# Layer 0's state-space scan: chunks of 128 with carried states in place of whole-length decay matrices

### What is the reference?

```python
def step(s, xs):
    qc, kc, vc, ac = xs                      # C, B, x * dt, log decay of a chunk of 128
    cum = jnp.cumsum(ac.astype(F32), axis=1)
    cum_h = cum.transpose(0, 2, 1)
    decay = jnp.exp(jnp.where(lower, cum_h[..., :, None] - cum_h[..., None, :], -jnp.inf))
    scores = jnp.einsum("bihd,bjhd->bhij", qc, kc) * decay
    y = (jnp.einsum("bhij,bjhe->bihe", scores, vc)
         + jnp.einsum("bihd,bhde->bihe", qc * jnp.exp(cum)[..., None], s))
    total = cum[:, -1]
    w_in = jnp.exp(total[:, None, :] - cum)
    s_new = s * jnp.exp(total)[..., None, None] + jnp.einsum("bjhd,bjhe->bhde", kc * w_in[..., None], vc)
    return s_new, y
```

### Which lines change?

The scan is made in chunks of 128 tokens (one context, four latent), for four heads of a group at once. Running sums are made within each chunk, for both directions on 64 partitions (8 forward and 8 backward sums, each with its high and low part). `by_head` spreads a chunk's sums over four heads. The exponents of a 128 x 128 block for four heads are three fp32r matmuls of 512 columns added in one bank: sums of the row, minus sums of the column, and a mask of -2^100 beyond the triangle (`exponents`). ScalarE makes one exponential of 512 columns, VectorE one product with C.B (kept only on the diagonal). States of both directions stand stacked on 128 partitions: `local_states` makes each chunk's own, `step` carries them from chunk to chunk, and `outputs` adds one product with them to two products with the decayed blocks. x times dt is made by GpSimd. The skip and the gate are applied per chunk (`y_in`) inside the loop. C is laid on both halves of the partitions by VectorE during attention; GpSimd makes masks and selectors there. Modulation panels use three slots instead of two. Copies of x, B and C.B out of PSUM go from VectorE to ScalarE. The splits of attention's output stand at the last four items of the loop.

The core of the diff (declarations of tiles and semaphores, and the removed loops, which the kernel above shows, are left out; the parts stand in the order of orders and slots, SP, PE, ScalarE, VectorE, GpSimd):

```diff
+        X_ORDER = (1, 4, 2, 3, 0)
+        chunks = [(t, g) for t in range(TT) for g in range(2)]
+        e_of = lambda u, d: four(nbuf[(2 * u + d) % 4][:, 0:4 * P])
+        LOCAL = (None, mix[:, 1, :], mix[:, 2, :], mix[:, 0, :], mix[:, 1, :])
+        ADA_SLOTS = (ada_raw[0], raw[0], raw[1])
+        ADA_AFTER = [1 + (u in (1, 2, 3, 5)) for u in range(2 * TT)]
...
 for n in range(8, ADA_JOBS):
-    s = n % 2
-    if n < 10:
-        eng.wait_ge(S[f"w_lo{s}"], 4)
-    else:
-        eng.wait_ge(S["ada_used"], n - 1)
-    load(raw[s][:, :].rearrange("p (k n) -> p k n", n=W), kpn(w_ada)[:, :, n * W:n * W + W], f"raw_in{s}")
+    k = (n - 8) % 3
+    if n >= 11:
+        eng.wait_ge(S["ada_used"], n - 2)
+    elif k:
+        eng.wait_ge(S[f"w_lo{k - 1}"], 4)
+    dst = ADA_SLOTS[k][:, :].rearrange("p (k n) -> p k n", n=W)
+    load(dst, kpn(w_ada)[:, :, n * W:n * W + W], f"raw_in{k - 1}" if k else "ada_in0")
 sp.skip("ada_used", ADA_JOBS - 8)
-eng.wait_ge(S["ada_used"], sp.now("ada_used"))
 for j in range(2):
     s = slot()
+    eng.wait_ge(S["ada_used"], ADA_JOBS - 2 + j)
     dst = raw[s][:, :].rearrange("p (i n) -> p i n", n=2 * W)
...
+eng.wait_ge(S["arep_ready"], pe.next("arep_ready"))
 for t in range(TT):
...
+    for d, tri in enumerate((upto, onward)):
+        last = mm(accf[0:64, tok(t)], a_rep[:, t, d, :], tri[:, :], start=(d == 0), stop=(d == 1))
+last.then_inc(S["cumT_made"], pe.up("cumT_made"))
+for d, tri in enumerate((onward, upto)):
+    last = mm(mix[:, 0, d * TT * NH:(d + 1) * TT * NH], tri[:, :], a_tok[:, :, d * NH:(d + 1) * NH], start=True, stop=True)
+last.then_inc(S["csum_made"], pe.up("csum_made"))
 eng.wait_ge(S["conv_ready"], pe.next("conv_ready"))
 for t in range(TT):
...
+    last = eng.transpose(mixf[:, 512 + t * P:512 + (t + 1) * P], conv[:, ST, pad(t)], ident[:, :])
+last.then_inc(S["bt_made"], pe.up("bt_made"))
...
+for n, t in enumerate(X_ORDER):
+    if n >= 2:
+        eng.wait_ge(S["xt_read"], n - 1)
     for j in range(ST):
+        last = eng.transpose(acc[:, 2 + n % 2, j * P:(j + 1) * P], conv[:, j, pad(t)], ident[:, :])
     last.then_inc(S["xt_made"], pe.up("xt_made"))
...
+jobs = iter(range(8, ADA_JOBS))
+ada_next = lambda: (lambda n: ada_job(0, n, n > 8))(next(jobs))
+ada_next()
+eng.wait_ge(S["c2_ready"], 1)
+def ecum_of(n):
+    t, g = X_ORDER[n // 2], n % 2
+    eng.wait_ge(S["r_ready"], n // 2 + 1)
+    if n >= 2:
+        eng.wait_ge(S["ecum_ready"], n - 1)
+    ins = mm(acc[:, n % 2, :], sel_wide[0:64, g, :], R_of(t), start=True, stop=True)
+    ins.then_inc(S["ecum_made"], pe.up("ecum_made"))
+def local_states(s):
+    eng.wait_ge(S["xw_ready"], 2 * s)
+    for g in range(2):
+        for d in range(2):
+            t = 0 if s == 4 else (s, TT - s)[d]
+            last = mm(LOCAL[s][HD * d:HD * d + HD, g * 4 * HD:(g + 1) * 4 * HD], b_tok[:, t, g * HD:(g + 1) * HD],
+                      xw[:, (s - 1) % 2, d, g * 4 * HD:(g + 1) * 4 * HD], start=True, stop=True)
+    last.then_inc(S["loc_made"], pe.up("loc_made"))
+for n in range(4):
+    ecum_of(n)
+eng.wait_ge(S["g_read"], 2)
+local_states(1)
+for n in range(4, 8):
+    ecum_of(n)
+local_states(2)
+eng.wait_ge(S["wst_arg"], 1)
+local_states(3)
 eng.wait_ge(S["xt_read"], TT)
...
+c_dot_b(0, [acc[:, 2 + g, 0:P] for g in range(2)]).then_inc(S["g_made"], pe.up("g_made"))
+ada_next()
+eng.wait_ge(S["z_ready"], 1)
+local_states(4)
+eng.wait_ge(S["r_ready"], TT)
+eng.wait_ge(S["ecum_ready"], 8)
+eng.wait_ge(S["g_read"], 4)
+def exponents(u):
+    t, g = chunks[u]
+    if u >= 2:
+        eng.wait_ge(S["e_ready"], 2 * u - 2)
+    for d in range(2):
+        out, dg = acc[:, (2 * u + d) % 4, :], 2 * d + g
+        mm(out, sel_dg[0:64, dg:dg + 1].broadcast_to([64, P]), R_of(t), start=True, stop=False)
+        mm(out, cumx[:, tok(t)], sel_of[0:64, dg, :].unsqueeze(2).broadcast_to([64, 4, P]), start=False, stop=False)
+        ins = mm(out, ident_r[:, :], mask_r[:, d, :].unsqueeze(1).broadcast_to([P, 4, P]), start=False, stop=True)
+        ins.then_inc(S["arg_made"], pe.up("arg_made"))
+def outputs(u):
+    t, g = chunks[u]
+    if g == 0:
+        eng.wait_ge(S["xd_ready"], 2 * t + 2)
+        if t == 0:
+            eng.wait_ge(S["s_out_ready"], 1)
+        else:
+            eng.wait_ge(S["z_ready"], 3)
+        if t >= 2:
+            eng.wait_ge(S["y_read"], t - 1)
+    eng.wait_ge(S["m_ready"], 2 * u + 2)
+    if t:
+        eng.wait_ge(S["ce_ready"], 2 * (t - 1) + g + 1)
+    for j in (2 * g, 2 * g + 1):
+        out = [mix[HD * b:HD * b + HD, 1 + t % 2, j * P:(j + 1) * P] for b in range(2)]
+        col = [slice((2 * j + b) * HD, (2 * j + b + 1) * HD) for b in range(2)]
         for d in range(2):
...
+            for b in range(2):
+                last = mm(out[b], xd[d][:, t, col[b]], e_of(u, d)[:, 2 * (j % 2) + b, :],
+                          start=(d == 0), stop=(d == 1 and t == 0))
+        if t:
+            for b in range(2):
+                last = mm(out[b], S_all[:, t - 1, col[b]], four(ecum[:, t - 1, g, :])[:, 2 * (j % 2) + b, :],
+                          start=False, stop=True)
+    last.then_inc(S["y_made"], pe.up("y_made"))
+exponents(0)
+for u in range(2 * TT):
+    if u + 1 < 2 * TT:
+        exponents(u + 1)
+    ada_next()
+    outputs(u)
+    if ADA_AFTER[u] > 1:
+        ada_next()
 ada_turn(0, ADA_JOBS - 1)
...
+eng.wait_ge(S["cumT_made"], ac.next("cumT_made"))
+act(cumx[:, :], accf[0:64, 0:N], ACT.Copy).then_inc(S["cumT_hi"], ac.up("cumT_hi"))
+def x_in(n):
+    eng.wait_ge(S["xt_made"], n + 1)
+    ins = act(x_tok[:, X_ORDER[n], :], acc[:, 2 + n % 2, :], ACT.Copy)
+    ins.then_inc(S["xt_read"], ac.up("xt_read"))
+x_in(0)
+eng.wait_ge(S["bt_made"], ac.next("bt_made"))
+ins = act(b_tok[:, :, :].rearrange("p t c -> p (t c)"), mixf[:, 512:512 + N], ACT.Copy)
+ins.then_inc(S["bt_read"], ac.up("bt_read"))
+x_in(1)
 eng.wait_ge(S["wst_arg"], ac.next("wst_arg"))
...
+act(wst[:, :, :, :], wst[:, :, :, :], ACT.Exp).then_inc(S["wst_exp"], ac.up("wst_exp"))
+for n in range(2, TT):
+    x_in(n)
+eng.wait_ge(S["g_made"], 1)
+for g in range(2):
+    ins = act(G[:, g, 1:, :], mix[:, 1 + g, :].rearrange("p (t n) -> p t n", t=LT), ACT.Copy)
+    ins.then_inc(S["g_read"], ac.up("g_read"))
+ada_rows()
+eng.wait_ge(S["kv_gone"], 1)
+for n in range(8):
+    eng.wait_ge(S["ecum_made"], n + 1)
+    ins = act(ecum[:, X_ORDER[n // 2] - 1, n % 2, :], acc[:, n % 2, :], ACT.Exp)
+    ins.then_inc(S["ecum_ready"], ac.up("ecum_ready"))
+eng.wait_ge(S["g_made"], 2)
+for g in range(2):
+    ins = act(G[:, g, 0, :], acc[:, 2 + g, 0:P], ACT.Copy)
+    ins.then_inc(S["g_read"], ac.up("g_read"))
+ada_rows()
 for s in range(2):
...
+    ac.skip(f"raw_in{s}", 32 * 5)
+for u in range(2 * TT):
+    for d in range(2):
+        eng.wait_ge(S["arg_made"], 2 * u + d + 1)
+        if u >= 2:
+            eng.wait_ge(S["y_made"], u - 1)
+        ins = act(e_of(u, d), four(acc[:, (2 * u + d) % 4, :]), ACT.Exp)
+        ins.then_inc(S["e_ready"], ac.up("e_ready"))
+    for _ in range(ADA_AFTER[u]):
+        ada_rows()
+    if u >= 6:
+        if u == 6:
+            eng.wait_ge(S["xd_ready"], 2 * TT)
+            eng.wait_ge(S["xw_ready"], 8)
+        act(h_hi[:, u - 6, :], attT[:, u - 6, :], ACT.Copy).then_inc(S["h_hi"], ac.up("h_hi"))
 split_hi()
...
 split_hi()
...
+    if p == 2:
+        eng.wait_ge(S["conv_ready"], v.next("conv_ready"))
+    if 2 <= p < 6:
+        g, b = divmod(p - 2, 2)
+        eng.tensor_copy(C2[HD * b:HD * b + HD, g, :], conv[HD * g:HD * g + HD, ST + 1, LAT])
+eng.wait_ge(S["csum_made"], v.next("csum_made"))
+by_dir = lambda a: a.rearrange("p t (d h) -> p d t h", d=2)
+for d in range(2):
+    ins = tt(wst[:, d, :, :], mix[:, 0, d * TT * NH:(d + 1) * TT * NH].rearrange("p (t h) -> p t h", t=TT),
+             a_tok[:, :, d * NH:(d + 1) * NH], ALU.subtract)
+ins.then_inc(S["wst_arg"], v.up("wst_arg"))
+eng.wait_ge(S["cumT_hi"], v.next("cumT_hi"))
+tt(cumx[32:64, :], accf[32:64, 0:N], cumx[32:64, :].bitcast(f32), ALU.subtract).then_inc(S["dve"], v.up("dve"))
 eng.wait_ge(S[v.last], v.ended())
...
+def by_head(n):
+    t = X_ORDER[n]
+    ins = tt(four(R_of(t)), cumx[:, tok(t)].bitcast(f32).unsqueeze(1).broadcast_to([64, 4, P]),
+             sel4[0:64, :].unsqueeze(2).broadcast_to([64, 4, P]), ALU.mult)
+    ins.then_inc(S["r_ready"], v.up("r_ready"))
+def weighted(s):
+    if s >= 3:
+        eng.wait_ge(S["loc_made"], s - 2)
+    for d in range(2):
+        t = 0 if s == 4 else (s, TT - s)[d]
+        eng.wait_ge(S["xt_read"], X_ORDER.index(t) + 1)
+        ins = tt(heads(xw[:, (s - 1) % 2, d, :]), heads(x_tok[:, t, :]),
+                 wdt[:, d, t, :].unsqueeze(2).broadcast_to([P, NH, HD]), ALU.mult)
+        ins.then_inc(S["xw_ready"], v.up("xw_ready"))
+def step(s):
+    eng.wait_ge(S["loc_made"], s)
+    eng.wait_ge(S["ecum_ready"], 4 if s == 1 else 8)
+    for d, t, t_ in ((0, s, s + 1), (1, TT - s, LT - s)):
+        half = slice(HD * d, HD * d + HD)
+        i = (P - 1, 0)[d]
```

(73 more changed lines are left out.)

282 lines of the change are left out of this document (83 added, 199 removed).

### Where does the old version spend its time?

One profiled execution on the slowest core, in us unless ns is written; L12 is line 12 of the kernel. 1 busy time (PEld: TensorE's weight loads), 2 busy tenths in 40 slices (PEclk: granted clock), 3 DMA queues, 4 the chain that ended last, 5 costly groups with the idle time before them and its releaser, 6 DMA issues.

```text
span 2175.8 us, 32014 instructions
## 1 busy us (share of the span) xinstructions
PE 2050.3 (94%) x13251; PEld 1842.8 (85%) x13251; DVE 1040.6 (48%) x1677; ACT 538.9 (25%) x719; POOL 53.6 (2%) x100
## 2 busy tenths in 40 slices
PE   5999988798999999998999999999998999999997
PEld 3997865488999999998859859869768999999997
DVE  5276548786225224326527337327438325324335
ACT  2325413313221221122313212212212321221221
POOL 0001200000000000000000000000000000000000
PEclk8899979898999999999999999999998999999998
DMA  8220014433443343332312212213202222222211
GB/s 256 83 80 1 2 38 157 122 96 117 120 131 97 116 154 97 97 106 88 106 39 87 78 39 91 74 39 106 77 21 78 59 77 75 74 67 76 78 58 49
DMA packets 213538, 185.30 MB, mean 85 GB/s; under 512 B 10866, under 2 KB 198706, under 8 KB 213426
## 3 DMA queue, kind: packets, MB, share of 16 engines
q1 hardware_dynamic: 209504, 172.27, 25.7%
q0 software_dynamic: 3616, 11.29, 1.6%
q10 hardware_dynamic: 305, 0.10, 0.0%
HBM read 176.42 MB, written 7.21 MB: 84 GB/s over the span
## 4 chain that ended last, share of the span: by engine, by line
PE 86%; DVE 9%; ACT 2%; issue 1%; DMA 0%; POOL 0%; DVEq 0%; SPq 0%; ACTq 0%
PE acc L524 60%; PE acc L870 4%; PE acc L896 3%; PE acc L911 3%; PE acc L550 2%; PE acc L710 2%; PE mix L579 2%; PE acc L537 2%; PE mix L887 1%; PE acc L774 1%; PE mix L680 1%; PE mix L870 1%; PE acc L699 1%; PE mix L594 1%; DVE h_lo L1356 1%
## 5 line engine op out<-in xcount | busy, mean ns | idle before, releaser
L524 PE MATMUL acc<-h_hi,w_hi 128*128 128x320 f32 x2144 | 495.6, 312 | 25.5 <-DVE h_lo L1356 6.3
L524 PE MATMUL acc<-h_lo,w_hi 128*128 128x320 f32 x2144 | 490.3, 310 | 0.0
L524 PE MATMUL acc<-h_hi,w_lo 128*128 128x320 f32 x2144 | 490.0, 310 | 0.0
L524 PEld LDWEIGHTS acc<-h_hi,w_hi 128*128 128x128 f32 x2144 | 358.1, 189 | 41.4 <-issue 33.9
L968 ACT ACTIVATE w_hi<-raw 128x2048 fp32r<-128x2048 f32 x112 | 214.3, 1914 | 694.9 <-PE acc L524 638.9
L1284 DVE TENSOR_TENSOR w_lo<-raw,w_hi 128x2048 fp32r<-128x2048 f32 x112 | 256.7, 2292 | 251.1 <-ACT w_hi L968 247.2
L524 PEld LDWEIGHTS acc<-h_lo,w_hi 128*128 128x128 f32 x2144 | 360.2, 189 | 0.0
L524 PEld LDWEIGHTS acc<-h_hi,w_lo 128*128 128x128 f32 x2144 | 360.2, 189 | 0.0
L1690 DVE TENSOR_TENSOR gu<-silu_g,acc 128x640 f32<-128x640 f32 x44 | 36.1, 821 | 416.6 <-PE acc L524 407.8
L1378 DVE SCALAR_TENSOR_TENSOR xT<-acc,mod,xT 128x128 f32<-128x128 f32 (+2 forms) x288 | 109.0, 434 | 137.2 <-PE acc L524 135.2
L524 PE MATMUL acc<-gu_hi,w_hi 128*128 128x320 f32 x704 | 160.7, 309 | 0.7 <-DVE gu_lo L1699 0.7
(11 more groups left out here) (289 smaller groups left out, 2380.8 us busy)
## 6 DMA issues: line engine op xcount, KB each, us to landing
raw<-in_l_w_in_dram SPq DMA_DIRECT2D x64, 512.0 KB, 4.4
ada_raw<-in_l_w_ada_dram SPq DMA_DIRECT2D x52, 512.0 KB, 4.5
raw<-in_l_w_gate_dram SPq DMA_DIRECT2D x44, 512.0 KB, 4.1
raw<-in_l_w_up_dram SPq DMA_DIRECT2D x44, 512.0 KB, 5.4
raw<-in_l_w_ada_dram SPq DMA_DIRECT2D x34, 512.0 KB, 4.6
raw<-in_l_w_down_dram SPq DMA_DIRECT2D x32, 512.0 KB, 4.5
raw<-in_l_w_out_dram SPq DMA_DIRECT2D x24, 512.0 KB, 4.7
raw<-in_l_w_down_dram SPq DMA_DIRECT2D x16, 384.0 KB, 3.8
```

What stands on the lines that cost most here:

```text
L524: last = mm(acc[:, 2 * r + b, 0:HALF], w[:, k * cols + col:k * cols + col + P], x[:, k, b * HALF:(b + 1) * HALF], start=(k == 0 and n == 0 ...
```

### How fast was the old version?

| what | value |
|---|---|
| median of 3 runs | 2177.48 us (2177.27 to 2179.65) |
| the profiled execution's own time | 2177.39 us |
| its span, first to last instruction | 2175.8 us |
| PE busy | 2050.3 us (94%) |
| PEld busy | 1842.8 us (85%) |
| DVE busy | 1040.6 us (48%) |
| ACT busy | 538.9 us (25%) |
| POOL busy | 53.6 us (2%) |
| mean granted TensorE clock | 0.964 of full speed |
| chain that ended last, by engine | PE 86%, DVE 9%, ACT 2%, issue 1% |

### What did the forecast say?

No engine alone bounds the scan: engines take turns head by head. Preamble 31, loop 46.5 + 3 + 2, gap 3 make 86 us for 151 (-65); projection -4, attention +2: 2177.4 - 65 - 4 + 2 = 2110 us, range 2098 to 2140.

### Faster or slower?

Faster: a run takes 2.5% less time than it did.

The changed kernel took 2123.67 us (median of 4 runs, 2115.85 to 2124.65) beside 2177.38 us for the kernel before: ratio 0.9746, 95% interval 0.9731 to 0.9761. That is inside the range (2098 to 2140) and faster, as forecast, but 13.7 us above the 2110 us named as likeliest.

A forecast was written before the change was run, and what follows sets the result against it.

The forecast's parts named there:

- low-clock: Rival: handovers leave PE idle, so the loop runs at 1.2 GHz, 88 us instead of 46.5; kernel 2156 us; chance 0.09.
- no-overlap: Rival: the loop's items are not overlapped, 151 us instead of 51 for the loop; kernel 2210 us; chance 0.04.
- the one of fp32 speed: Rival: fp32r matmuls with spread operands cost 0.90 us instead of 0.23, some 68 add 45 us; kernel 2155; chance 0.04.
- The loop's sum: Ten-item loop, PE after the first output: exponents 11.0, outputs 14.6, modulation jobs 20.9, together 46.5 us, before handovers and panel waits.
- The handovers (3): In the loop: handovers between engines of 0.3 us at each of ten items, adding 3 us.
- panels (2): In the loop: waits for modulation panels' transfers, between nothing and 12 us, taken as 2 us.
- panel rival: Rival: modulation panels set the loop's pace, 13 x 4.5 = 58.5 us; kernel 2121 us; chance 0.12.
- The preamble: Sums, transposes, B.C and carried states before the loop: between VectorE's 27 us and PE's 36 at half clock, taken as 31.
- a rival of 0.10: In the preamble: GpSimd's products double VectorE's products of two SBUF operands, adding 6.8 us; kernel 2117 us; chance 0.10.
- The prediction's own sign of being wrong: Wrong if PE waits for masked products every item, VectorE's 512-column products exceed 0.8 us beside GpSimd, or jobs await transfers.
- later the exponents keep it busy: In the preamble: PE idles in the first half, then exponents occupy it; given for taking 31 us between 27 and 36.
- The gap of 3 us: Between loop and output projection: VectorE takes y in and splits attention's tile and a panel, half covered by PE; 3 us.

The follow-up runs named there:

- the first profile: Profiled execution among the first four runs of the changed kernel, unaltered: 2115.85 us, where the median was 2123.67 us.
- experiment 1: The changed kernel run again with no edit: 2127.21 us, ratio 0.9777 to the kernel before; its profiled run took 2126.11 us.
- experiment 2: Changed kernel, with GpSimd's eight products for chunks 1 to 4 held back until VectorE has carried the states: 2115.92 us, ratio 0.9725.
- experiment 3: Changed kernel plus 18 unread matmuls in TensorE's hole ahead of the third chunk's states, GpSimd's products left in place: 2106.29 us, ratio 0.9674.
- before, 320 waits: Kernel before, with 320 satisfied waits (160 instructions) added at the start of TensorE's program: 2181.17 us, ratio 1.0013.
- changed, 64 waits: Changed kernel, with 64 satisfied waits (32 instructions) added at the start of TensorE's program: 2115.21 us, ratio 0.9711.
- experiments 1 and 4: The second of these: changed kernel with exponent and decay-spreading matmuls contracting over 128 rows instead of 64, upper rows zero: 2113.2 us, ratio 0.9708.

### Why was the prediction right, and where it was not?

**The main step was right.** The turns that engines took head by head are gone, PE bounds the loop at clock 1.00, and the low-clock and no-overlap rivals for the loop fall; so does the one of fp32 speed (0.21 to 0.42 us a matmul, not 0.90). Scan start to projection: 86 us forecast, 86.5 in the first profile, 92.1 in experiment 1's. The prediction named a shorter sum on each engine and overlap as what pays. The stretch before and after, columns as in group 1, tells their sizes:

```profile
282.39:433.31 150.92, 122.84 (x677) 75.13 (x678) 108.94 (x351) 44.05 (x95) 0.00 (x0) 0.80 0.37 112
283.77:370.27 86.50, 76.18 (x713) 47.84 (x713) 55.24 (x84) 30.73 (x62) 13.80 (x10) 0.93 0.59 183
```

Of the 64.4 us, 46.7 are PE being busy for less time (less work, and at a higher clock) and 17.8 are PE standing still for less (28.1 us before, 10.3 after). VectorE's busy time is halved. No run separates the two causes further.

**The loop's sum came out by errors that cancel.** Forecast 46.5 + 3 + 2 = 51.5 us, measured 50.2 from the first outputs to the end of the last turn at 367.3. Exponents were priced at 0.23 us a matmul, after pairs of 128 rows; mixed heights made it 0.34 on average, so 16 blocks took 16.4 instead of 11.0. Outputs took 13.7 (2 x 1.02 + 8 x 1.46) instead of 14.6, jobs with their turns 20.0 (13 x 1.54) instead of 20.9. The handovers (3) and panels (2) cost nothing: PE waits 0.2 us in all. With the panels passing at a DMA share of 0.91 and 281 GB/s (324 to 367 us), the panel rival falls.

**The preamble is the step that failed.** I took 31 us, from VectorE's 27 and a PE at half clock, and treated GpSimd as a rival of 0.10. It took 33.3 and 38.2 us. With GpSimd held back (experiment 2) it took 26.7 at clock 1.00: VectorE's 27 was about right, and the 4 us that I had added for the clock of an idle PE covered, by luck, a part of what GpSimd cost. (The 36 us at half clock were mis-sized as well: 19.5 x 1.93 is 37.6, and 46.5 x 1.93 in the low-clock rival is 90 and not 88. Neither decided anything.) The rival is what happened: VectorE lost (8.8 - 5.9) + (5.7 - 4.1) us to the eight products that can be held back, 0.8 on the last spreading product, and some 1.7 to the two for chunk 0: about 7, priced at 6.8. But only 3.8 of them reached the outputs (experiment 3). The prediction's own sign of being wrong, VectorE's 512-column products above 0.8 us beside GpSimd, did appear. The sentence of the Trainium skill's GPSIMD Engine Reference (Specifications) on shared SBUF interfaces agrees with the trace: products of two SBUF operands go from 0.68 to 1.14 us on average, those with one in PSUM stay at 0.69. I gave it a low chance since no row of before showed it; where the Trainium skill names the very pattern and no row speaks against it, it should have been in the sum. What I had not seen is the second half of its price: the hole it makes in TensorE's work drops the clock, which cost 3 us in one profile and 8 in another. My "later the exponents keep it busy" was right about the work and wrong about when the clock returns.

**Prices of GpSimd.** Products 1.41 us (2.4 taken). The estimate from the Trainium skill's GPSIMD Engine Reference (Performance versus the Vector engine) was 1.1. The work aside in attention 0.29 + 0.66 + 0.72 = 1.7 us instead of 3.0, and the scan began 1.4 us later instead of 2.

**End and projection.** The gap of 3 us came as forecast (2.99, VectorE's w_lo). The projection's first half takes 36.2 us, not 34.6: after the gap the clock is at 0.64 for 8 us. It took 35.2 in the kernel of experiment 3, where that clock was 0.79.

**What no step had: layer 1.** By the mark of the projection's second half I was off by 1.2 us in the first profile (65.8 for 67) and by 7.1 in the second (59.9); the heads added 4.9 and 9.0. Against experiment 1's 2126.1 us that makes the 16 us missing to 2110. An edit that changes the number of instructions ahead of a loop moves that loop; here it made a second stall per turn. The changed kernel's worth without stalls on either side, from the first to the last sum of squares: 2109.5 us (before, 320 waits) to 2056.0 (changed, 64 waits), 53.5 us; with the hole filled too 2045.9, so 63.6. These are single profiles: the one with 320 waits has the scan of 146.0 us, the one with 64 waits the late return of the clock.

### What carries over to other kernels?

Price a hole in TensorE's work at more than its length: the lower clock behind it cost 3 to 8 us here after 5 us of waiting, and matmuls that nobody reads, put into the hole, gave that back. Whether the hole also makes the spread between runs isn't shown: with it filled, four runs lie within 3 us, but so do those of experiments 1 and 4, which keep it. Keep GpSimd's products out of a stretch in which VectorE bounds with products of two SBUF operands, and keep the height of consecutive matmuls alike, with zeros if need be. Before judging a small gain or loss, compare the count of instruction packets and the stalls at the back edges of loops further on: 4 to 13 us of this comparison were the place of untouched code.

### What was not expected of the hardware?

- Matmuls of 512 columns in the order 64, 64, 128 rows start every 0.31 to 0.42 us, at 128 rows throughout every 0.21 to 0.24. The weight load starts early where the height stays, and with its matmul where it changes.
- After the same hole of 5.26 us, in the same program, the granted clock came back after about 7 us in one execution and about 19 in another.
- A loop of three back edges whose code didn't change lasted 157.4, 158.9 or 160 to 163 us a turn. Waits added at the program's start, and nothing else, took it to 157.4: 32 instructions of them in the changed kernel, 126 or 160 in the one before, where 32 did nothing.
